# Projecting the first two token groups from unnormalised tokens and scaling the results

### Which function is being tuned?

```python
def rmsnorm(x, g):
    y = xf * lax.rsqrt(jnp.mean(xf * xf, axis=-1, keepdims=True) + RMS_EPS)
    return (y * g.astype(jnp.float32)).astype(x.dtype)
...
h = rmsnorm(x, norm_g)
z = h @ w_in
qa, ka, va, ga, xb, gb, qc, fc, ic, gc = split_columns(z)
```

### Which lines change?

The first four parts of x now hold four channel blocks by 256 tokens, two parts to each of groups 0 and 1, instead of eight blocks by 128 tokens. For these groups ScalarE copies x times the gain as the high part and VectorE makes the low part (U); the products of the first channel block row of k start on the first half. Squares and sums (T) follow, and a matmul makes the sums in both layouts (TS): per column for k, per partition for v. The copies out of PSUM multiply by the factor: k on VectorE (ke, before on ScalarE), v on ScalarE. The normed h of both groups is still made for the later passes (N, NX), in slot 2, and stored from there. par is loaded from ScalarE's queue, x has one more buffer, and the preparation of group 3 stands one product later.

```diff
-XPARTS = [(t, P) for t in range(0, PRE, P)] + [(PRE, NO - P), (PRE + NO - P, P)]
+UG = 2
+NU = 2 * UG
+XPARTS = [(t, OWN) for t in range(0, UG * OWN, OWN)] + [(t, P) for t in range(UG * OWN, PRE, P)] + [(PRE, NO - P), (PRE + NO - P, P)]
...
-        x["r"] = s % XR
+        x["r"] = s if s <= XR else (s - XR - 1) % XR
...
-    start = [("const",), ("X1", 0), ("XS", 0), ("X1", 1), ("X2", 0), ("XS", 1), ("X2", 1), ("W", 0), ("X3", 0), ("X3", 1),
-             ("W", 1), ("W", 2)]
+    start = [("const",), ("U", 0), ("W", 0), ("U", 1), ("W", 1), ("T", 0), ("T", 1), ("W", 2), ("W", 3), ("ke", 0), ("W", 4), ("W", 5)]
+    v1, v2, v3 = (first_of[v] for v in (1, 2, 3))
+    post[1] += [("TS", 0), ("ke", 1), ("U", 2)]
+    post[2] += [("ke", 2), ("U", 3)]
+    post[3] += [("T", 2), ("T", 3)]
+    post[v1] += [("TS", 1), ("ke", v1)]
+    post[v1 + 1] += [("ke", v1 + 1)]
+    post[v1 + 2] += [("ke", v1 + 2)]
+    late = {v1 + 3: [("N", 0), ("NX", 0), ("N", 1)], v1 + 4: [("NX", 1), ("D", 0)], v2 + 2: [("N", 2), ("N", 3)], v2 + 3: [("NX", 2), ("NX", 3)], v2 + 4: [("D", 1)]}
...
-        if i < 2:
-            post[i] += [("W", 3), ("W", 4)] if i == 0 else [("W", 5)]
...
-    for v in range(1, own_visit + 1):
+    for v in range(UG, own_visit + 1):
...
-            early = v > 1 and k == 0
-            post[e0 + at_k[k] - early].append(step)
+            early = v not in (3, 4) and k == 0
+            post[e0 + at_k[k] - early + (v == 3)].append(step)
...
                 load_x(0)
+                load_w(0)
                 load_x(1)
-                dma(par[:], i_par).then_inc(S["par_in"], 16)
-                load_w(0)
...
+            elif k == "U":
+                i, x = s[1], xs[s[1]]
+                act.wait_ge(S[f"x_in{x['r']}"], 16 * x["use"])
+                act.wait_ge(S["par_in"], 16)
+                for c in range(KD // 2):
+                    at = PN + u_chunk(i) + c
+                    ins = A(u_part(h_hi[x["slot"]], i)[:, c, :], u_raw(i)[:, c, :], ACT.Copy, scale=par[:, at:at + 1])
+                ins.then_inc(S["h_hi"], 1)
...
+                A(rs, bank(s)[:, 0:OWN], ACT.Ln, scale=1.0 / D, bias=eps).then_inc(S["u_ln"], 1)
+                A(rt, bank(s)[:, OWN:OWN + 2], ACT.Ln, scale=1.0 / D, bias=eps).then_inc(S["u_ln"], 1)
...
+            elif k == "NX":
+                i, x = s[1], xs[s[1]]
+                act.wait_ge(S["n_norm"], i + 1)
+                if x["g"]:
+                    act.wait_ge(S["h_store2"], 32 * x["g"])
+                A(u_part(h_hi[2], i), u_raw(i), ACT.Copy).then_inc(S["n_hi"], 1)
...
+                        A(dst, z[:n, 0:AW], ACT.Copy, scale=x_rt[:, e["j"]:e["j"] + 1]).then_inc(S["v_out"], 1)
...
+            elif k == "ke":
+
+                e = ev[s[1]]
+                dve.wait_ge(S["z_done"], e["i"] + 1)
+                dve.wait_ge(S["u_rstd"], e["g"] + 1)
+                TT(kfar[:, e["c"], :, e["g"] * QI:(e["g"] + 1) * QI], ri(Z[e["i"] % 3][:, 0:OWN]), ri(u_rs[e["g"]][:]), ALU.mult).then_inc(S["k_first"], 1)
...
+            halves = e["g"] < UG and e["kind"] == "k" and not e["c"]
...
+                if halves and not c % (KD // 2):
+                    pe.wait_ge(S["h_lo"], 2 * e["g"] + half + 1)
```

More of the change, by code:

```diff
@@ L159, in plan @@
             e["ready"] = last_half[own_visit] if e["g"] == NG else last_half[e["visit"]]
-            if "j" in e and e["g"] != NG:
+            if "j" in e and UG <= e["g"] < NG:
                 e["ready"] -= 1 - e["j"] % 2
@@ L227, in plan @@
             at_k = (0, 0, 1, 1, 2, 2, 2, 2)
-            early = v > 1 and k == 0
-            post[e0 + at_k[k] - early].append(step)
-    for v in range(own_visit):
-        post[first_of[v] + 3 if v < 2 else first_of[v] - 2].append(("D", visits[v][1]))
+            early = v not in (3, 4) and k == 0
+            post[e0 + at_k[k] - early + (v == 3)].append(step)
+    for at, what in late.items():
+        post[at] += what
+    for v in range(UG, own_visit):
+        post[first_of[v] - 2].append(("D", visits[v][1]))
     post[first_of[2] + 1].append(("consts",))
@@ L335, in build @@
     x_raw = [sb(f"x_raw{r}", [P, KD * XW]) for r in range(2)]
-    x_sq, x_sum = sb("x_sq", [P, KD * XW]), [sb(f"x_sum{r}", [P, XW]) for r in range(2)]
+    x_sq, x_sum_at = sb("x_sq", [P, KD * XW]), end
+    x_sum = [sb(f"x_sum{r}", [P, XW]) for r in range(2)]
     x_rs = [sb(f"x_rs{r}", [P, XW]) for r in range(2)]
+    u_sum = nc.alloc_sbuf_tensor_at("u_sum", [P, OWN], F32, offset=x_sum_at)
     mix, hq = sb("mix", [P, 9, NO]), sb("hq", [P, NH, NO])
@@ L346, in build @@
     eps, f_carry = misc[:, 0:1], misc[:, 1:].rearrange("p (h x) -> p h x", x=2)
+    x_rt = sb("x_rt", [P, NU])
     small = sb("small_sb", [P, NCH, 8])
@@ L371, in build @@
     w_first = nc.alloc_sbuf_tensor_at("w_first", [P, RAWS0 - RAWS, D], F32, offset=end)
+    spare = end + 4 * (RAWS0 - RAWS) * D
+    x_raw.append(nc.alloc_sbuf_tensor_at("x_raw5", [P, KD * P], F32, offset=spare))
+    u_rs = [nc.alloc_sbuf_tensor_at(f"u_rs{g}", [P, OWN], F32, offset=spare + 4 * KD * P + 4 * OWN * g) for g in range(UG)]
     s_kv = [sb(f"s_kv{r}", [P, NCH * KPIECE]) for r in range(2)]
@@ L421, in build @@
     vs = [e["i"] for e in ev if "j" in e]
+    k_out = lambda u: (S["k_first"], u + 1) if u < NCH * UG else (S["k_out"], u + 1 - NCH * UG)
     def z_read(e):
@@ L428, in z_read @@
             return S["gated"], e["gate"] + 1
-        return S[{"k": "k_out", "q": "q_out", "xb": "l_x", "f": "f_rel"}[k]], e["u"] + 1
+        if k == "k":
+            return k_out(e["u"])
+        return S[{"q": "q_out", "xb": "l_x", "f": "f_rel"}[k]], e["u"] + 1
     g_use, g_read = {}, []
@@ L440, in build @@
         if s[0] == "XS":
-            use(s, "x_ln", s[1] + 1)
+            use(s, "x_ln", s[1] + 1 - NU)
+        elif s[0] == "TS":
+            use(s, "u_ln", 2 * s[1] + 2)
         elif s[0] == "l3":
@@ L472, in build @@
     f_events = by_kind("f")
+    u_chunk = lambda i: i % 2 * (KD // 2)
+    u_part = lambda t, i: t[:, u_chunk(i):u_chunk(i) + KD // 2, 0:OWN]
+    u_raw = lambda i: x_raw[xs[i]["r"]][:, 0:KD * P].rearrange("p (k t) -> p k t", k=KD // 2)
     own_f = {e["c"]: e for e in f_events if e["g"] == NG}
@@ L483, in build @@
     lev3 = lambda t, l: t[:, 0:lev_n(l)].rearrange("p (c w) -> p c w", w=2 * HALVES[l])
-    h_stored = lambda r, upto: 32 * len([g for g in range(upto) if g % 2 == r])
+    h_stored = lambda r, upto: 32 * len([g for g in range(UG, upto) if g % 2 == r])
     v_stored = lambda r, upto: 16 * len([k for k in range(upto) if k % 2 == r])
@@ L537, in load_w @@
             elif i < NW:
-                sp.wait_ge(S["x_sum"], 2 * (NG + 1))
+                sp.wait_ge(S["x_sum"], 2 * (NG + 1) - NU)
                 if i == NW - 1:
@@ L556, in load_x @@
             if x["last"] is not None:
-                sp.wait_ge(S["h_lo"], x["last"] + 1)
+                sp.wait_ge(S["n_lo" if x["last"] < NU else "h_lo"], x["last"] + 1)
             dma(x_raw[r][:, 0:KD * n], i_x[:, KD * x["t0"]:KD * (x["t0"] + n)]).then_inc(S[f"x_in{r}"], 16)
@@ L566, in load_h @@
             sp.wait_ge(S["z_done"], loads[v]["free"])
+            sp.wait_ge(S["h_store2"], 32 * UG)
             for k in range(2):
@@ L605, in _ @@
                 for i in range(3):
-                    sp.wait_ge(S[raw_in(i + 2)[0]], 16)
+                    sp.wait_ge(S[raw_in(i + 3)[0]], 16)
                     load_x(i + 2)
+                load_x(5)
             elif k == "consts":
@@ L637, in _ @@
                 load_w(s[1])
-            elif k == "X3":
-                load_x(s[1] + XR)
+            elif k in ("X3", "NX"):
+                if s[1] != XR:
+                    load_x(s[1] + XR + (s[1] < XR))
+            elif k == "D" and s[1] < UG:
+                g = s[1]
+                sp.wait_ge(S["n_lo"], 2 * g + 2)
+                for d, t in ((d_hi, h_hi), (d_lo, h_lo)):
+                    dma(d[g].rearrange("p (k t) -> p k t", k=KD), t[2][:, :, 0:OWN].bitcast(F32)).then_inc(S["h_store2"], 16)
             elif k == "D":
@@ L659, in _ @@
                     c = e["c"]
-                    sp.wait_ge(S["k_out"], e["u"] + 1)
+                    sp.wait_ge(*k_out(e["u"]))
                     dma(o_k[c * P:(c + 1) * P, :], knear[:, c, NEAR - OWN:]).then_inc(S["ko_store"], 16)
@@ L665, in _ @@
                     sp.wait_ge(*ended)
+                sp.wait_ge(S["h_lo"], XR + 1)
                 dma(s_mask[:], i_smask).then_inc(S["sm_in"], 16)
@@ L756, in _ @@
                 x = xs[s[1]]
[L757 to L760, removed]
+                if s[1] == NU:
+                    pool.wait_ge(S["h_lo"], NU)
                 cols = slice(x["off"], x["off"] + x["n"])
@@ L764, in _ @@
                                 ALU.subtract).then_inc(S["h_lo"], 1)
+            elif k == "NX":
+                i = s[1]
+                pool.wait_ge(S["n_hi"], i + 1)
+                V.tensor_tensor(u_part(h_lo[2], i), u_raw(i), u_part(h_hi[2], i), ALU.subtract).then_inc(S["n_lo"], 1)
```

(113 more changed lines are left out.)

### What did one profiled run look like?

One profiled execution on the slowest core, in us unless ns is written; L12 is line 12 of the kernel. 1 busy time (PEld: TensorE's weight loads), 2 busy tenths in 40 slices (PEclk: granted clock), 3 DMA queues, 4 the chain that ended last, 5 costly groups with the idle time before them and its releaser, 6 DMA issues.

```text
span 747.3 us, 16895 instructions; the slowest of 8 cores (739.9 to 747.3 us)
## 1 busy us (share of the span) xinstructions
PE 696.8 (93%) x5240; PEld 650.2 (87%) x5240; DVE 442.1 (59%) x1049; ACT 368.4 (49%) x804; POOL 178.0 (24%) x213
## 2 busy tenths in 40 slices
PE   0899999999989999999999999879999999999995
PEld 0799899998879999889898898679999999998995
DVE  5653344563553445655557457776867777679734
ACT  5433433333453265366556656754545545457532
POOL 0022222220001200000000002253534435358430
PEclk9999999999998999999999999988999999999999
DMA  8456995345782913514321401427030320202202
GB/s 238 131 190 212 273 329 190 134 149 158 245 251 84 299 65 135 152 32 143 93 81 37 155 22 57 137 103 295 26 114 22 135 109 28 114 23 86 87 1 80
DMA packets 38549, 97.44 MB, mean 130 GB/s; under 512 B 15464, under 2 KB 23936, under 8 KB 33200
## 3 DMA queue, kind: packets, MB, share of 16 engines
q1 hardware_dynamic: 38464, 96.37, 39.5%
HBM read 73.47 MB, written 23.28 MB: 129 GB/s over the span
## 4 chain that ended last, share of the span: by engine, by line
PE 74%; DVE 10%; DMA 5%; issue 4%; ACT 4%; POOL 3%; SPq 0%; DVEq 0%; ACTq 0%; POOLq 0%
PE z L1386 18%; PE z L1387 16%; PE z L1388 16%; DVE x_raw L1086 4%; PE g L1416 3%; DMA d_lo<-h_lo 3%; PE g L1446 3%; POOL h_lo L763 2%; PE sc L1473 2%; PE sc L1528 2%; PE o L1550 2%; PE g L1540 1%; PE sc L1457 1%; ACT h_hi L850 1%; DMA x_raw<-x 1%
## 5 line engine op out<-in xcount | busy, mean ns | idle before, releaser
L1386 PE MATMUL z<-h_hi,w_hi 128*128 128x256 f32 (+1 forms) x942 | 281.2, 299 | 14.1 <-POOL h_lo L763 7.2
L1387 PE MATMUL z<-h_lo,w_hi 128*128 128x256 f32 (+1 forms) x942 | 271.3, 288 | 0.0
L1388 PE MATMUL z<-h_hi,w_lo 128*128 128x256 f32 (+1 forms) x942 | 271.0, 288 | 0.0
L1386 PEld LDWEIGHTS z<-h_hi,w_hi 128*128 128x128 f32 x942 | 184.3, 196 | 23.7 <-issue 20.2
L1387 PEld LDWEIGHTS z<-h_lo,w_hi 128*128 128x128 f32 x942 | 184.6, 196 | 0.1
L1388 PEld LDWEIGHTS z<-h_hi,w_lo 128*128 128x128 f32 x942 | 184.1, 195 | 0.0
L1386 PE MATMUL z<-w_hi,h_hi 128*128 128x384 f32 (+1 forms) x272 | 95.0, 349 | 0.0
L1388 PE MATMUL z<-w_hi,h_lo 128*128 128x384 f32 (+1 forms) x272 | 91.7, 337 | 0.0
L1387 PE MATMUL z<-w_lo,h_hi 128*128 128x384 f32 (+1 forms) x272 | 91.6, 337 | 0.0
L774 POOL TENSOR_TENSOR l_i<-l_i,l_sq 128x256 f32<-128x256 f32 (+1 forms) x24 | 18.6, 794 | 188.5 <-DVE l_sq L1277 188.5
L763 POOL TENSOR_TENSOR h_lo<-x_raw,h_hi 128x1024 fp32r<-128x1024 f32 (+1 forms) x14 | 33.5, 2400 | 122.4 <-ACT h_hi L850 122.4
(11 more groups left out here) (275 smaller groups left out, 1214.4 us busy)
## 6 DMA issues: line engine op xcount, KB each, us to landing
h_hi<-d_hi SPq DMA_DIRECT2D x13, 1024.0 KB, 5.5
h_lo<-d_lo SPq DMA_DIRECT2D x13, 1024.0 KB, 8.2
w_big<-w SPq DMA_DIRECT2D x22, 512.0 KB, 5.0
x_raw<-x SPq DMA_DIRECT2D x15, 512.0 KB, 7.3
d_hi<-h_hi SPq DMA_DIRECT2D x7, 1024.0 KB, 8.0
d_lo<-h_lo SPq DMA_DIRECT2D x7, 1024.0 KB, 11.2
wo_raw<-wo SPq DMA_DIRECT2D x9, 512.0 KB, 4.1
d_v<-v_st SPq DMA_DIRECT2D x16, 192.0 KB
```

The lines of the kernel that those rows point to most:

```text
L1386: mm(dst, a_hi, b_hi, start=start, stop=False)
L1387: mm(dst, a_hi, b_lo, start=False, stop=False)
L1388: return mm(dst, a_lo, b_hi, start=False, stop=stop)
```

### How fast was the old version?

| what | value |
|---|---|
| median of 3 runs | 749.67 us (749.29 to 750.81) |
| the profiled execution's own time | 748.83 us |
| span of its slowest core (core 2) | 747.3 us |
| TensorE busy | 696.8 us, 93% of the span |
| VectorE busy | 442.1 us, 59% |
| ScalarE busy | 368.4 us, 49% |
| GpSimd busy | 178.0 us, 24% |
| DMA moved | 97.44 MB, mean 130 GB/s |

### What did the forecast say?

Up to about 160 us TensorE was taken as the limit, interrupted by waits for normalised tokens, with an idle opening. The sum was 10.4 - 3.5 - 1.5 = 5.4 us gained, giving 744.3 us, range 738.5 to 749.0.

### Did it help?

Run time went up by 1.7%.

The changed kernel is slower: 763.47 us (759.91 to 764.33, 4 runs) against 750.24 us, a ratio of 1.0171, 95% interval 1.0151 to 1.0191. In some executions the cores of a die run slower at a lower granted clock: times here are medians of all executions, ratios are of those without that. Three fences hold the changed kernel's slowest core (core 1). The first is the head of its page and the clock line of the slices; the second its timeline of the opening (start us, us, engine, line, operation, [idle before <-releaser]); the third the waits of TensorE from 0 to 130 us (total, times, longest).

The account below looks back on a forecast made before the run.

Parts of the forecast that it names:

- The opening: Before TensorE's first product: with the factor off that path, the product starts near 12.5 us instead of 19.46, 7 us sooner.
- The lead at group 2: Start of group 2's products, 62.8 us before: about 10.4 us sooner, 7 from the first product and some 3.4 inside group 0.
- What is given back: Losses after group 2's start, taken off the 10.4 us lead: 3.5 us and another 1.5 us.
- the later preparation of group 3 with the late norms: Group 3's preparation one product later, about 3 us, with later norms of groups 0 and 1 on VectorE: minus 3.5 us.
- the wait for the factor and later loads of x: VectorE's wait for the first factor ahead of two weight splits, and later x loads for group 4: another 1.5 us lost.
- the way to the slow side: Extra VectorE work and delayed stores and x loads make groups 3 and 4 each wait 7 us: 753 us; no separate chance.
- The late norm: Later norms of groups 0 and 1 on VectorE, counted within the 3.5 us loss beside about 3 us for group 3's preparation.
- Behind 160 us: After about 160 us nothing depends on the change, so the lead of 5.4 us should last.

### Why was the prediction wrong?

**The main cause.** The change makes groups 0 and 1 keep their x until they are normed a second time for the later passes (the late norm), and x of groups 3 and 4 could be asked for only when that was done. Buffers were held, so loads came late, so TensorE waited, and on the slowest core its granted clock was 0.77 to 0.88 in stretches of 20 us, where it had been 1.00. From the first product of group 2 to that of group 4 the kernel before took 38.4 us in the mean of the cores and the changed one 55.8. With the same number of buffers shared out in another way (group 3's x in those of group 2, x of groups 4 and 5 in those of groups 0 and 1), so that the loads are asked for sooner, that stretch took 46.7 us and the kernel 751.55 us, 2.8 behind the kernel before in the same session instead of 13.2. The second cause is the late norm's work, 4.1 to 4.8 us of the stretch. Where the same bubble returns on an engine that should be full, the Trainium skill (Perfetto Trace Analysis, section Optimization Strategy) says that it can mean too little SBUF for the next tile, by buffer count or size. By that rule, the traces agree in part: two more buffers took 9.4 us off the stretch, but the same number in another order took off 9.1, so what counted was which buffer a load had to wait for.

**The opening: right.** The forecast put the first product near 12.5 us, 7 us sooner. It started at 9.7 to 12.5. On core 1 par, the table with the gain, let the copies start at 7.96 us, and copies, subtractions and weight split took 4.34 us from there to the first product, where the forecast had 4.5.

**The lead at group 2: right on some cores, too large on others.** The forecast was 10.4 us. Core 0 had 11.6 (51.9 against 63.5); the mean was 6.2 and core 1, the slowest, had 1.8. The first product came 7.9 us sooner in the mean (11.1 against 19.0), but groups 0 and 1, which the forecast had 3.4 us shorter, took 1.7 us longer (45.4 against 43.7 us). On the late cores x and the weights land later: from 2 to 4 us the DMA engines of cores 1, 2, 4 and 6 moved 125 to 136 GB/s, those of the other four 219 to 241. The last of the six first weights reached ScalarE at 22.82 us on core 1 and at 18.37 on core 0, and the products for v of group 0, which need it, began at 28.4 and 24.0. From 20 to 40 us the granted clock was 0.83 on core 1 and 1.00 on core 0. On five cores group 2's start also waited for a GpSimd subtraction that took 4.02 us beside the late norm, where the other three had 2.46 or 2.47. The forecast read one core and took its opening for all; the time is that of the slowest. Asking for par behind x and leaving the gain out took 1.1 us off the latest first product and brought the time to 758.19, 9.4 us behind the kernel before in its session.

**What is given back: the step that failed.** The forecast gave back 3.5 us for the later preparation of group 3 with the late norms, and 1.5 for the wait for the factor and later loads of x: 5.0 in all. Groups 2 and 3 gave back 17.4 (55.8 - 38.4). The loads are the mis-sized term: other buffers for x took 9.1 us off the stretch, two extra buffers 9.4. The forecast had seen that x now waits for the late norms, priced it inside 1.5 us, and kept it as the way to the slow side, at 753; it never followed the order of SyncE's issues, and its sum counted later loads for group 4 alone. That order is what it left out: group 3's second part of x was asked for at 65.68 us, behind group 2's stores, and took 11.10 us to land, and group 4's first part was asked for 50 us later than before (94 against 44).

**The late norm: mis-sized, too.** The forecast's 3.5 us held about 3 for the moved preparation and so some 0.5 for the norm. Cut to one column, the norm gave back 4.1 us of the stretch with x late, and 4.8 with x in time and the sooner order (45.7 to 40.9; the time from 750.29 to 746.10 us). Part of it is not its own length but that of its neighbour: GpSimd's subtraction took 4.02 us instead of 2.41 beside it. The Trainium skill (SBUF — State Buffer, section Who interferes with whom) says that a VectorE instruction with two SBUF inputs contends with a GpSimd instruction that reads SBUF. The late norm has two such inputs, x and the factor, and the trace agrees, with 4.02 against 2.41. With two more buffers of x, moving the preparation of groups 3 and 4 back to its old place was worth only 0.7 us of the stretch while the late norm was there, against the 3 us that the forecast took for group 3's.

**Behind 160 us: right.** From the first product of the core's own group to the end the cores took 582 to 590 us before and 582 to 586 after; all that the change does, it does ahead of that.

What stays open: the last 2.5 us of the stretch (40.9 against 38.4), for which a trace shows ScalarE waiting for group 0's store and no run took that wait away; and why one core of each pair gets less of the DMA rate at the start.

### What carries over to other kernels?

Work that is put off keeps its inputs: when a change postpones the last use of a buffer, find the load that waits for that buffer, and count from the moment it can now be asked for, with the stores that stand ahead of it on the same queue. Here an early start worth 6 us turned into a loss of 13 us, above all because loads were asked for late, one of them at 94 us instead of 44, when its data was due; other buffers for the same loads brought the loss down to 2.8 us. And look at the opening of all cores before taking a lead from one: the slowest core sets the time.

### What did the runs show of the hardware?

- In each pair of neighbouring cores (0 and 1, 2 and 3, 4 and 5, 6 and 7) one core starts early and one late. In the changed kernel the first products are at 9.7 and 12.3, 11.5 and 10.0, 12.1 and 10.3, 12.5 and 10.6 us. With two more buffers they are at 11.6 and 10.6, 9.8 and 11.9, 10.0 and 12.0, 9.8 and 12.1: which of the two is late changes from trace to trace. Before the change the two of a pair differed by 0.9 to 2.5 us.
- The late core is the one whose DMA engines move less at the start. From 2 to 4 us the late cores moved 125 to 136 GB/s and the early ones 219 to 241 in the changed kernel, 160 to 168 and 238 to 246 in the kernel before, and 135 to 160 and 231 to 264 with par asked for behind x. The same holds in every pair of all eight traces.
- A GpSimd subtraction of 128 x 1024 takes 2.41 us alone and 4.02 beside VectorE's multiply of two SBUF tensors. Which of the two waits is not fixed: on core 1 of the changed kernel the subtraction took 4.02 us and the multiplies of the late norm 3.24, on core 0 the subtraction 2.46 and the multiplies 7.53. Without a subtraction beside them the multiplies took 3.25 (with two more buffers, core 3). On core 1 the two overlap for 1.81 us, of which the subtraction lost 1.61.
- Waits of TensorE cost more than their length here: in the stretches of 20 us with waits on core 1 the granted clocks were 0.88, 0.77 and 0.83, where the kernel before had 1.00, and TensorE was busy for 44.47 us with the products of groups 2 and 3 instead of 35.75.
